# Reordering the recurrence steps on TensorE, ScalarE and VectorE in a hybrid attention/HGRN2 layer

**Profiler page.** One profiled execution on the slowest core, in us unless ns is written; L12 is line 12 of the kernel. 1 busy time (PEld: TensorE's weight loads), 2 busy tenths in 40 slices (PEclk: granted clock), 3 DMA queues, 4 the chain that ended last, 5 costly groups with the idle time before them and its releaser, 6 DMA issues.

```text
span 678.1 us, 11873 instructions; the slowest of 8 cores (671.4 to 678.1 us)
## 1 busy us (share of the span) xinstructions
PE 514.4 (76%) x3488; PEld 243.2 (36%) x3488; DVE 476.5 (70%) x840; ACT 403.1 (59%) x659; POOL 195.5 (29%) x142
## 2 busy tenths in 40 slices
PE   0598759988997767778888886577687876897791
PEld 0244234544544433334444443223333332333230
DVE  2133018898989775677777777678788999888572
ACT  1000348787877534577767775678867767774432
POOL 6000001221122230012332223012204465446477
PEclk9999869999998968799999999688999999897796
DMA  9999973130317590000000005500301112211333
GB/s 175 184 154 243 249 140 111 53 87 26 110 55 133 103 125 0 1 1 1 1 1 2 0 2 98 91 1 1 125 1 63 64 62 95 94 63 66 121 125 124
DMA packets 32414, 53.42 MB, mean 79 GB/s; under 512 B 1632, under 2 KB 26336, under 8 KB 32224
## 3 DMA queue, kind: packets, MB, share of 16 engines
q0 software_dynamic: 19808, 17.83, 18.6%
q1 hardware_dynamic: 12544, 34.84, 16.0%
HBM read 56.86 MB, written 8.39 MB: 96 GB/s over the span
## 4 chain that ended last, share of the span: by engine, by line
ACT 27%; DVE 23%; issue 17%; PE 16%; DMA 10%; POOL 3%; SPq 2%; ACTq 1%; DVEq 1%; POOLq 0%
PE pr L211 8%; DMA xt<-xT 5%; ACT y L610 4%; DVE y L760 4%; ACT x L614 3%; ACT sig L612 3%; ACT x L608 3%; DMA stg<-tab 3%; SPq L999 2%; PE ps L211 2%; ACT x L570 2%; DMA vx<-vt 2%; DVE y L762 2%; DVE rb L708 2%; ACT px L535 2%
## 5 line engine op out<-in xcount | busy, mean ns | idle before, releaser
L211 PE MATMUL ps<-xt,w 128*128 128x512 bf16 x576 | 148.8, 405 | 0.2 <-ACT x L608 0.2
L211 PE MATMUL pr<-w,xt 128*128 128x512 bf16 x352 | 84.9, 394 | 28.3 <-DMA w<-w_in 24.1
L211 PE MATMUL pr<-xt,w 128*128 128x512 bf16 x384 | 96.6, 400 | 4.3 <-DMA w<-w_in 4.3
L211 PEld LDWEIGHTS ps<-xt,w 128*128 128x128 bf16 x576 | 55.0, 103 | 62.6 <-issue 14.5
L963 POOL TENSOR_TENSOR s<-yr,cm 128x384 bf16<-128x384 f32 x32 | 26.4, 826 | 163.8 <-DVE yr L805 163.8
L924 POOL TENSOR_TENSOR rb<-tg,rb 128x512 f32<-128x512 f32 x16 | 29.9, 1869 | 149.6 <-DVE rb L708 149.6
L500 ACT ACTIVATE kx<-pr,cst 128x512 bf16<-128x512 f32 (+1 forms) x48 | 26.5, 615 | 76.5 <-PE pr L232 57.9
L211 PEld LDWEIGHTS pr<-w,xt 128*128 128x128 bf16 x352 | 35.0, 101 | 72.9 <-issue 36.1
L959 POOL TENSOR_SCALAR s<-yc,cm 128x128 bf16<-128x128 f32 x32 | 40.8, 1276 | 57.7 <-ACT cm L578 57.7
L708 DVE RECIPROCAL rb<-pv 128x256 f32<-128x256 f32 x32 | 55.7, 1744 | 0.0
L978 POOL TENSOR_TENSOR lnb<-lnb,lnp 128x1024 f32<-128x1024 f32 x16 | 41.1, 2571 | 50.0 <-ACT lnb L641 50.0
(11 more groups left out here) (109 smaller groups left out, 1025.7 us busy)
## 6 DMA issues: line engine op xcount, KB each, us to landing
stg<-tab SPq DMA_DIRECT2D x12, 896.0 KB, 6.0
w<-w_in POOLq DMA_DIRECT2D x8, 1024.0 KB, 25.4
lnb<-xN SPq DMA_DIRECT2D x16, 512.0 KB, 3.4
out<-lnb SPq DMA_DIRECT2D x16, 512.0 KB, 2.7
vx<-vt SPq DMA_DIRECT2D x32, 160.0 KB, 12.2
xt<-xT POOLq DMA_DIRECT2D x4, 1024.0 KB, 35.8
xt<-xT POOLq DMA_DIRECT2D x4, 512.0 KB, 62.4
w<-w_out POOLq DMA_DIRECT2D x2, 1024.0 KB, 14.7
```

What stands on the lines that cost most here:

```text
L211: ins = e.matmul(out, lhsT=lhs(k), rhs=rhs(k), start=(k == 0), stop=(k == 7))
```

**Starting point.**

| Stretch of the trace | what runs | PE busy | DVE busy | ACT busy | granted clock |
|---|---|---|---|---|---|
| whole span | all | 514.4 us | 476.5 us | 403.1 us | 0.919 |
| 380 to 420 us | forward units, first of the backward | 31.77 us | 30.83 us | 28.74 us | 1.00 |
| 460 to 500 us | backward units with gate and norm | 31.31 us | 32.52 us | 33.60 us | 0.87 |
| 540 to 580 us | the same with output tiles | 30.53 us | 35.98 us | 29.30 us | 1.00 |

**Task.**

```python
h = x @ w_in + b_in                     # x (2, 8192, 1024), w_in (1024, 4608)
q_a, k_a, v_a, g_a, q_h, z_fwd, z_bwd, i_h, g_h = split(h)      # 512 wide each
o_a = neighbourhood_attention(q_a, k_a, v_a, rpb) * silu(g_a)   # 8 heads, 8x16 window
# forget gates, one per direction (4 heads of 128):
f = lb + (1 - lb) * sigmoid(z);  logf, k = log(f), 1 - f
# chunkwise HGRN2, forwards and (on flipped tokens) backwards:
b = cumsum(logf)                                   # within a chunk
o_inter = (q * exp(b)) @ S
a[t, s] = (q_t * exp(b_t - b_s)) . k_s  for s <= t;  o_intra = a @ v
S = exp(b_last) * S + (k * exp(b_last - b)).T @ v
o_h = rms_norm(o_fwd + o_bwd) * gain * silu(g_h)
y = concat([o_a, o_h]) @ w_out + b_out
out = layer_norm(2 ** 0.25 * x + y) * ln_gain + ln_bias
```

**Patch.** Nothing is computed that was not computed before; the order inside a step differs, and two buffers change roles. The first gate function's logarithm is now written over X in place of Y1, the key factor goes to X, and the query factor to Y1, so the gate no longer waits for the query product of unit z-2. Step numbers (z, u, o, k) are those of before.

TensorE, one step:

```diff
-                if 0 <= o < 40 and unit(o)[3]:
-                    omat(o)
-                if here:
-                    tmat(n)
                 if z < 40:
                     zblk(z)
                 if here:
-                    kvmat(n)
-                if z < 20 and unit(z)[3]:
-                    qhblk(z)
+                    tmat(n)
                 if n < 0:
                     vblk(2 * n + 4)
                     vblk(2 * n + 5)
                 if here and n < 20:
                     vblk(4 + n)
+                if 0 <= o < 40 and unit(o)[3]:
+                    omat(o)
+                if z < 20 and unit(z)[3]:
+                    qhblk(z)
                 if here and n >= 20 and unit(n)[3]:
                     ghblk(n)
+                if here:
+                    kvmat(n)
+                if 0 <= k < 16:
+                    yhalf(k, 0)
                 if 20 <= o < 40 and unit(o)[3]:
                     ssmat(o)
                 if 0 <= k < 16:
-                    yhalf(k, 0)
                     yhalf(k, 1)
```

```diff
+                if z < 40:
+                    d, g, h, local = unit(z)
+                    e.wait_ge(S["pz"], z + 1)
+                    if z >= 2:
+                        e.wait_ge(S["vke"], z - 1)
+                    e.activation(out=X[z % 2][:, 1:513], in_=BZ, func=AF.Exp, ...).then_inc(S["ae"], 1)
+                    e.wait_ge(S["ae"], z + 1)
+                    e.activation(out=X[z % 2][:, 1:513], in_=X[z % 2][:, 1:513], func=AF.Ln, ...).then_inc(S["al1"], 1)
+                    e.wait_ge(S["al1"], z + 1)
+                    e.activation(out=SIG[z % 2][:, :], in_=X[z % 2][:, 1:513], func=AF.Exp, scale=-1.0).then_inc(S["asg"], 1)
+                    e.wait_ge(S["asg"], z + 1)
+                    e.activation(out=X[z % 2][:, 1:513], in_=SIG[z % 2][:, :], func=AF.Ln, ...).then_inc(S["alf"], 1)
+                if here:
+                    (KET[n % 2] <- BT, as before)
                 if 0 <= u < 40:
                     d, g, h, local = unit(u)
                     e.wait_ge(S["vsu"], u + 1)
+                    e.activation(out=X[u % 2][:, 1:513], in_=Y1[u % 2][:, :], func=AF.Exp, scale=-1.0 if d == 0 else 1.0).then_inc(S["akx"], 1)
                     if local:
-                        e.activation(out=X[u % 2][:, 1:513], in_=Y1[u % 2][:, :], func=AF.Exp, scale=1.0 if d == 0 else -1.0).then_inc(S["aqx"], 1)
-                        e.wait_ge(S["aqx"], loc(u))
-                    e.activation(out=Y1[u % 2][:, :], in_=Y1[u % 2][:, :], func=AF.Exp, scale=-1.0 if d == 0 else 1.0).then_inc(S["akx"], 1)
+                        e.wait_ge(S["akx"], u + 1)
+                        e.activation(out=Y1[u % 2][:, :], in_=Y1[u % 2][:, :], func=AF.Exp, scale=1.0 if d == 0 else -1.0).then_inc(S["aqx"], 1)
```

The order of VectorE, whose instructions keep their form (the tile's first half now has its sums taken ahead of the unit's last two products):

```diff
-  tile kk second half; values 3+n; O32(o); KE(u), QE(u); AT(n); state(n); norm factor kk; scan(z); GE(n); OH(o); tile k first half
+  AT(n); O32(o); scan(z); values 4+n; KE(u), QE(u); tile kk second half; state(n); GE(n); norm factor kk; tile k first half; OH(o)
```

More of the change, by code:

```diff
@@ L565, in _ @@
                 here = 0 <= n < 40
+                if z < 40:
[3 more added lines that the diff above has]
+                        e.wait_ge(S["vke"], z - 1)
+                    e.activation(out=X[z % 2][:, 1:513], in_=BZ, func=AF.Exp, scale=-1.0, bias=dc(D_NZ + 4 * d + h)).then_inc(S["ae"], 1)
+                    e.wait_ge(S["ae"], z + 1)
+                    e.activation(out=X[z % 2][:, 1:513], in_=X[z % 2][:, 1:513], func=AF.Ln, bias=dc(D_ONE)).then_inc(S["al1"], 1)
+                    e.wait_ge(S["al1"], z + 1)
+                    e.activation(out=SIG[z % 2][:, :], in_=X[z % 2][:, 1:513], func=AF.Exp, scale=-1.0).then_inc(S["asg"], 1)
+                    e.wait_ge(S["asg"], z + 1)
+                    e.activation(out=X[z % 2][:, 1:513], in_=SIG[z % 2][:, :], func=AF.Ln, scale=dc(D_OML + 4 * d + h),
+                                 bias=dc(D_LB + 4 * d + h)).then_inc(S["alf"], 1)
+                if here:
+                    e.wait_ge(S["pT"], n + 1)
+                    if n >= 2:
+                        e.wait_ge(S["pKV"], n - 1)
+                    e.activation(out=KET[n % 2][:, :], in_=BT, func=AF.Identity).then_inc(S["aket"], 1)
                 if 0 <= u < 40:
@@ L578, in _ @@
                     e.activation(out=CM[u % 2][:, :], in_=PSM[u % 2][:, :], func=AF.Exp).then_inc(S["acm"], 1)
[L579 to L583, removed]
                 if 0 <= o < 20 and unit(o)[3]:
@@ L587, in _ @@
                     e.activation(out=OF[:, g - 1, h, :], in_=BO, func=AF.Identity).then_inc(S["aof"], 1)
+                if z < 20 and unit(z)[3]:
+                    _, g, h, _ = unit(z)
+                    e.wait_ge(S["pq"], loc(z))
+                    if z == 4:
+                        e.wait_ge(S["gpr"], 16)
+                    e.activation(out=QS[:, g - 1, h, :], in_=BQ, func=AF.Identity, bias=cc(C_QH + h)).then_inc(S["aqv"], 1)
                 if 20 <= o < 40 and unit(o)[3]:
@@ L595, in _ @@
                     e.activation(out=RS[:, :], in_=O32[o % 2][:, :], func=AF.Square).then_inc(S["asq"], 1)
[L596 to L621, removed]
                 if here and n >= 20 and unit(n)[3]:
@@ L632, in _ @@
                     e.activation(out=GE[n % 2][:, :], in_=GE[n % 2][:, :], func=AF.Exp, scale=-1.0).then_inc(S["ags"], 1)
+                if 0 <= k < 16:
+                    e.wait_ge(S["vag"], k + 1)
+                    e.activation(out=MV[k % 2][:, 14:15], in_=MV[k % 2][:, 13:14], func=AF.Ln, bias=dc(D_LE)).then_inc(S["alnv"], 1)
+                    e.wait_ge(S["alnv"], k + 1)
+                    e.activation(out=MV[k % 2][:, 14:15], in_=MV[k % 2][:, 14:15], func=AF.Exp, scale=-0.5).then_inc(S["arsv"], 1)
                 if 20 <= o < 40 and unit(o)[3]:
@@ L809, in _ @@
                 here = 0 <= n < 40
+                if here and unit(n)[3]:
+                    d, g, h, local = unit(n)
+                    x = loc(n)
+                    e.wait_ge(S["pA"], x)
+                    if x == 1:
+                        e.wait_ge(S["ipool"], 2)
+                    if loc(n - 2) > 0:
+                        e.wait_ge(S["pO"], loc(n - 2))
+                    e.copy_predicated(out=AT[d][n % 2][:, :].rearrange("p (m t) -> p m t", m=4),
+                                      mask=MSK[d][:, :].unsqueeze(1).broadcast_to([128, 4, 128]),
+                                      data=BA.rearrange("p (m t) -> p m t", m=4)).then_inc(S["vat"], 1)
+                bo = 20 <= o < 40 and unit(o)[3]
+                if bo:
+                    _, g, h, _ = unit(o)
+                    x = loc(o) - 16
+                    e.wait_ge(S["pO"], loc(o))
+                    if x > 2:
+                        e.wait_ge(S["voh"], x - 2)
+                    e.tensor_tensor(out=O32[o % 2][:, :], in0=BO, in1=OF[:, g - 1, h, :], op=ALU.add).then_inc(S["vo"], 1)
+                if z < 40:
+                    scan(z)
+                if 0 <= n < 20:
+                    vevac(4 + n)
+                if 0 <= u < 40:
+                    d, g, h, local = unit(u)
+                    e.wait_ge(S["akx"], u + 1)
+                    if u >= 2:
+                        e.wait_ge(S["pT"], u - 1)
+                        if loc(u - 2) > 0:
+                            e.wait_ge(S["pA"], loc(u - 2))
+                    e.scalar_tensor_tensor(out=KE[u % 2][:, :], in0=SIG[u % 2][:, :], scalar=1.0, in1=X[u % 2][:, 1:513],
+                                           op0=ALU.subtract, op1=ALU.mult).then_inc(S["vke"], 1)
+                    if local:
+                        e.wait_ge(S["aqx"], loc(u))
+                        e.wait_ge(S["aqv"], u - 3 if d == 0 else 16)
+                        if loc(u - 2) > 0:
+                            e.wait_ge(S["pO"], loc(u - 2))
+                        e.scalar_tensor_tensor(out=QE[u % 2][:, :], in0=QS[:, g - 1, h, :], scalar=dc(D_NOML + 4 * d + h), in1=Y1[u % 2][:, :],
+                                               op0=ALU.mult, op1=ALU.mult).then_inc(S["vqe"], 1)
                 if 1 <= k < 17:
@@ L818, in _ @@
                     e.bn_aggr(out=MV[kk % 2][:, 12:14], in_=MV[kk % 2][:, 0:12]).then_inc(S["vag"], 1)
[L819 to L854, removed]
                 if here:
@@ L858, in _ @@
                     vevac(2 * n + 4)
[L859 to L867, removed]
+                    vevac(2 * n + 5)
                 if here and n >= 20 and unit(n)[3]:
@@ L873, in _ @@
                                            op0=ALU.add, op1=ALU.mult).then_inc(S["vgt2"], 1)
+                if 1 <= k < 17:
+                    kk = k - 1
+                    e.wait_ge(S["arsv"], kk + 1)
+                    e.scalar_tensor_tensor(out=MV[kk % 2][:, 15:16], in0=MV[kk % 2][:, 12:13], scalar=-1.0, in1=MV[kk % 2][:, 14:15],
+                                           op0=ALU.mult, op1=ALU.mult).then_inc(S["vnm"], 1)
+                if 0 <= k < 16:
```

(12 more changed lines are left out.)

**Effect.** The kernel now needs 3.0% more time.

The changed kernel takes 698.78 us (698.46 to 699.88, 4 runs) against 679.2 us (677.01 to 680.22, 4 runs) before: ratio 1.0296, 95% interval 1.0267 to 1.0324, so 19.6 us slower.

A forecast was written before the change was run, and what follows sets the result against it. No engine is full in forward steps; a ring between ScalarE and VectorE sets their period, while VectorE bounds steps with tiles. Gains of 10 + 1 + 3 + 1 = 15 us off 679.8 gave 665 us, range 655 to 677.

The forecast's parts named there:

- No work leaves VectorE, so I give these nine steps and the tail 1 us in all.: Nine steps with output tiles, and the tail: bound by VectorE, key product every 13.60 us; 1 us gained in all.
- Forward steps: 16 forward steps with output: about 7.0 us each instead of 7.67, 0.65 us less in each, 10 us gained.
- the ring: Forward step: gate on ScalarE, scan on VectorE, exponential on ScalarE, product on VectorE, all within one period of 7.67 us.
- 1 us from the steps beside them: Steps beside the 16 forward steps with output: 1 us gained.
- Backward steps without tiles: ScalarE and VectorE both end near saturation; some 0.4 us gained in each of five to nine steps, 3 us.
- The slower way that I named: Tile steps: normalisation ahead of gate makes VectorE wait 1.5 us at nine scans, forward gains nothing: 693 us; slower 0.09.

**Why the prediction was wrong.**

I had forecast 665 us, 15 us faster; it became 698.78 us, 19.6 us slower.

**Main cause: VectorE's instructions with two SBUF inputs stand still while GpSimd makes its layer norm passes (gain and bias, 1,024 columns each).** The change moved the first half of the output tile ahead of the output product and the second half far behind the scan. ScalarE's normalisation, which starts the passes (5.5 us for the pair), is released just before. So they now fall on the output product (2.44 us on average, 0.70 without them) and the scan (1.97 us, 1.23 without). Steps with tiles went from between 13.3 and 13.7 us to 15.08 in most; over all of them and the tail core 7 lost 10.3 + 7.0 = 17.3 us. With the tile's two halves alone put back on VectorE the kernel took 675.69 us, 23.1 less than changed and 3.1 less than before. With the passes cut to 8 columns the changed kernel took 664.27 us and the kernel before 668.55 us, so the sign of the change turned; between scans 32 and 39 that cut took 16.2 us off the changed kernel and 0.4 off the kernel before. This agrees with the Trainium skill, GPSIMD Engine Reference, section Key points: GpSimd shares its SBUF interfaces with VectorE, and contends with instructions that run in a two-port mode or have two SBUF inputs. Here it was nearly the whole overlap: 2.04 us of the pass lay over the output product, which grew by 1.9.

**The step that failed: "No work leaves VectorE, so I give these nine steps and the tail 1 us in all."** The term of 1 us gained was 17.3 us lost. I took each instruction's duration as fixed and asked only what waits for what. The rows read before the prediction spoke against that: the same key product took 0.69 us in a forward step and 1.53 us in a step with a tile, with no other shape. A look at what GpSimd did in that moment would have priced a move of VectorE's work under the passes.

**Forward steps: mechanism half right, size close.** I expected a step of 7.0 us instead of 7.67, bound by VectorE's own work or TensorE's, and a gain of 10 us in all. The steps took 6.99 to 7.4 us, and 7.4 us were gained between scans 4 and 20. The exponentials did leave the ring, but another one closed: there are two X buffers, and in nine of these sixteen steps the gate of the next unit waited last for the key product that frees one. In the other seven it waited last for TensorE's projection. VectorE was idle 0.4 to 0.8 us ahead of most scans, so it was not the bound. No run had a third X buffer, so what that would give is not shown.

**"1 us from the steps beside them": wrong side.** I had put them at a gain; in the first steps the changed kernel lost 7.0 us up to scan 4. With the value tiles emptied ahead of the scan in the two first steps alone, the kernel took 686.97 us, 11.8 less, and this start was 4 us shorter than before the change. The change had put the emptying of TensorE's single PSUM bank for values behind a scan that waits for ScalarE, and TensorE stood still 5.92 us for it.

**Backward steps without tiles.** I gave them 3 us. Those with output gave 3.7 us; those that mostly carry only state took 5.0 us more, four of them 7.9 to 8.1 us apart instead of 6.45 to 7.3. Copying the keys ahead of the gate in four of them gave back 1.4 us of this stretch; the other 3.6 us are measured but not explained by a run.

**The slower way that I named** (693 us) had VectorE idle at the scan behind ScalarE's normalisation. In the steps with tiles of the changed kernel it hardly waited there (0.6 us once between 520 and 640 us); with the passes cut the wait was 0.2 to 0.6 us. That its 693 us came near the measured time is luck: VectorE was not idle, its instructions were held up.

**What to carry to other kernels.**

Before moving VectorE's work inside a pipeline, lay GpSimd's long tensor passes beside it and sort VectorE's instructions by where they read: those with a PSUM operand or one input can run under the passes, those with two SBUF inputs should not. When one instruction has two mean durations in a profile at the same shape, look at the neighbour engine first. A PSUM bank of which there is one should be emptied ahead of any instruction that waits for another engine, in the first steps above all; here that alone was worth 11.8 us.

**What the runs showed of the hardware.**

- The instruction of VectorE that begins under a pass ends a fixed time behind the pass, however much of it lay under it: the output product 0.53 to 0.55 us, the scan 1.07 to 1.09 us (alone they take 0.69 and 1.23 us). In the kernel before, the key product ended 0.54 to 0.56 us behind it.
- The stop works both ways, by who starts first. With the tile's halves put back, GpSimd's first pass began at most 0.12 us before the end of a two-input instruction and took 2.36 or 2.37 us in the first eight tiles. In the changed kernel it took 2.85 us where it began 0.63 us before the end of VectorE's norm product (two SBUF inputs). The second took 2.35 us, and 2.62 us where it began 0.41 us before the end of the output product.
- GpSimd's instruction with one tensor input (128x128) took 0.60 us alone and 1.50 us where it began 1.10 us before the end of a scan. The scan's own growth of 0.95 us belongs to the pass before it. The other way about the stop was short: a query product that began 0.55 us before the end of such an instruction took 0.85 us against 0.74.
- Size does not protect: VectorE's product of 128x1 with two SBUF inputs, 0.16 us at its shortest, took 2.19 us in the kernel before, where it began 0.17 us after the start of a pass (at 652.23 us).
- VectorE's statistics of one SBUF input (0.69 us) and its sums with one PSUM operand (0.67 to 0.69 us) did not change under a pass.
- A stretch of instructions can be off the path: the kernel before paid 0.7 us per key product, and between scans 32 and 39 its steps were hardly shorter without it (93.83 against 94.22 us), because the scan then waited for ScalarE's gate.
